# Reordering the products ahead of the chunk inverse and the copies behind it in a gated delta rule mixer

### Which function is being tuned?

```python
def rms_norm(x, gain=None):
    xf = x.astype(jnp.float32)
    y = xf * lax.rsqrt(jnp.mean(xf * xf, axis=-1, keepdims=True) + RMS_EPS)
...
def gated_delta_rule(q, k, v, g, beta):
    """S_t = a_t (I - b_t k_t k_t^T) S_{t-1} + b_t k_t v_t^T ; o_t = S_t^T q_t / sqrt(dk).
    q, k (B,H,T,dk) L2-normed; v (B,H,T,dv); g (B,H,T) log-decay; beta (B,H,T).
    Chunked: within-chunk WY form via unit lower-triangular solve, scan across chunks."""
    b_, h, t, dk = q.shape
    dv = v.shape[-1]
    c = GDN_CHUNK
    n = t // c
    q = (q * dk ** -0.5).reshape(b_, h, n, c, dk)
    k = k.reshape(b_, h, n, c, dk)
    v = v.reshape(b_, h, n, c, dv)
    beta = beta.reshape(b_, h, n, c)
    g = lax.cumsum(g.reshape(b_, h, n, c), axis=3)
    idx = jnp.arange(c)
    strict = idx[:, None] > idx[None, :]
    causal = idx[:, None] >= idx[None, :]
    gdiff = g[..., :, None] - g[..., None, :]
    dec_strict = jnp.exp(jnp.where(strict, gdiff, -jnp.inf))
    dec_causal = jnp.exp(jnp.where(causal, gdiff, -jnp.inf))
    kb = k * beta[..., None]
    lower = jnp.einsum('bhnid,bhnjd->bhnij', kb, k) * dec_strict
    tri = jnp.eye(c, dtype=lower.dtype) + lower
    rhs = jnp.concatenate([v * beta[..., None], kb * jnp.exp(g)[..., None]], axis=-1)
    sol = lax.linalg.triangular_solve(tri, rhs, left_side=True, lower=True, unit_diagonal=True)
    u, w = sol[..., :dv], sol[..., dv:]
    qk_intra = jnp.einsum('bhnid,bhnjd->bhnij', q, k) * dec_causal
    g_last = g[..., -1]
    q_dec = q * jnp.exp(g)[..., None]
    k_dec = k * jnp.exp(g_last[..., None] - g)[..., None]
    xs = tuple(jnp.moveaxis(a, 2, 0) for a in (u, w, qk_intra, q_dec, k_dec, g_last))

    def step(state, inp):
        u_n, w_n, a_n, q_n, k_n, gl_n = inp
        v_new = u_n - jnp.einsum('bhcd,bhde->bhce', w_n, state)
        o_n = jnp.einsum('bhcd,bhde->bhce', q_n, state) + jnp.einsum('bhij,bhje->bhie', a_n, v_new)
        state = state * jnp.exp(gl_n)[..., None, None] + jnp.einsum('bhcd,bhce->bhde', k_n, v_new)
        return state, o_n

    s0 = jnp.zeros((b_, h, dk, dv), q.dtype)
    _, o = lax.scan(step, s0, xs)
    return jnp.moveaxis(o, 0, 2).reshape(b_, h, t, dv)

def stick_breaking_attention(q, k, v):
    """A[t,s] = sigmoid(z_ts) * prod_{s<j<t} (1 - sigmoid(z_tj)), s < t; o_t = sum_s A[t,s] v_s.
    q, k, v (B,H,T,d); swept over 128-query blocks."""
    b_, h, t, d = q.shape
    nb = t // SB_BLOCK
    scale = d ** -0.5
    qb = jnp.moveaxis(q.reshape(b_, h, nb, SB_BLOCK, d), 2, 0)
    kpos = jnp.arange(t)

    def block(args):
        q_i, i = args
        z = jnp.einsum('bhqd,bhkd->bhqk', q_i, k) * scale
        qpos = i * SB_BLOCK + jnp.arange(SB_BLOCK)
        mask = kpos[None, :] < qpos[:, None]
        log_fail = jnp.where(mask, jax.nn.log_sigmoid(-z), 0.0)
        later = lax.cumsum(log_fail, axis=3, reverse=True) - log_fail
        a = jnp.where(mask, jnp.exp(jax.nn.log_sigmoid(z) + later), 0.0)
        return jnp.einsum('bhqk,bhkd->bhqd', a, v)

    o = lax.map(block, (qb, jnp.arange(nb)))
    return jnp.moveaxis(o, 0, 2).reshape(b_, h, t, d)
```

### What was edited?

The products k kᵀ and k qᵀ now stand next to each other, behind both rounds of attention scores; they are written to banks 2 to 5 and wait until VectorE has taken all the scores. On VectorE the masked matrices `LT` and `AT` are formed behind `vb` and the second round of scores. GpSimd's product of q with its decay comes after level 1 and no longer after level 2. Behind the loop, one split of weights (`split_lo` of the second half of a slot) stands ahead of the copy of `wT` and no longer behind the first state; the first copy into `vn` stands behind the last exponents; and TensorE waits for `wT` and the decayed q ahead of the scan. In the norm, a square root of a constant ahead of the squares is left out.

```diff
--- before.py
+++ after.py
@@ -642,7 +642,6 @@
                 spread(pe, r, 2, xr, rx)
 
             def act_root(act):
-                act.activation(stat[:, 54:55], cst("one"), ACT.Sqrt)
                 for u, tiles in enumerate(UNITS):
                     act.wait_ge(*updated.at(u + 1))
                     if u >= 2:
@@ -1978,7 +1977,7 @@
 
                 def later_sums(h0):
 
-                    pe.wait_ge(*ats.at(1))
+                    pe.wait_ge(*vbs.at(1))
                     pe.wait_ge(*spd.at(h0 // 4 + 1))
                     if h0:
 
@@ -2025,14 +2024,19 @@
                 pe.wait_ge(*tk.at(2))
                 pe.wait_ge(*tka.at(2))
                 scores(0)
-                pe.wait_ge(*ktk.at(1))
-                for i in range(8):
-                    mm = pe.matmul(square(0, i), k8[:, i, :], kbT[:, i, :], start=True, stop=True)
-                mm.then_inc(*l0.one())
+                pe.wait_ge(*kbs.at(1))
                 transposes(pe, lambda i: v8[:, i, :], 8, 6, kvt)
                 pe.wait_ge(*zr.at(4))
                 scores(4)
-
+                pe.wait_ge(*zr.at(8))
+                for i in range(8):
+                    mm = pe.matmul(square(2, i), k8[:, i, :], kbT[:, i, :], start=True, stop=True)
+                mm.then_inc(*l0.one())
+                for i in range(8):
+                    mm = pe.matmul(square(4, i), k8[:, i, :], q8[:, i, :], start=True, stop=True)
+                mm.then_inc(*a0.one())
+
+                pe.wait_ge(*ktk.at(1))
                 pe.wait_ge(*ctd.at(1))
                 for i in range(8):
                     mm = pe.transpose(square(0, i), CT[0][:, i, :], ident)
@@ -2042,17 +2046,12 @@
                     pe.wait_ge(*ctd.at(v + 1))
                     if v == 1:
 
-                        pe.wait_ge(*zr.at(8))
+                        pe.wait_ge(*ats.at(1))
                     for g in range(2):
                         pe.wait_ge(*tup.at(2 * (v - 1) + g + 1))
                         for i in range(4 * g, 4 * g + 4):
                             mm = pe.matmul(square(2, i), CT[v % 2][:, i, :], T_[:, i, :], start=True, stop=True)
                         mm.then_inc(*wps.one())
-                    if v == 1:
-                        pe.wait_ge(*vbs.at(1))
-                        for i in range(8):
-                            mm = pe.matmul(square(6, i), k8[:, i, :], q8[:, i, :], start=True, stop=True)
-                        mm.then_inc(*a0.one())
                     for g in range(2):
                         pe.wait_ge(*wsb.at(2 * (v - 1) + g + 1))
                         pe.wait_ge(*uup.at(2 * (v - 1) + g + 1))
@@ -2074,15 +2073,14 @@
                     mm = pe.matmul(square(4, i), kg[:, i, :], U_[:, i, :], start=True, stop=True)
                 mm.then_inc(*wp_.one())
                 later_sums(6)
+                pe.wait_ge(*wts.at(1))
+                pe.wait_ge(*qds.at(1))
                 for n in range(4):
                     m, r = n // 2, n % 2
                     rows, old = slice(64 * r, 64 * r + 64), states[n % 2]
                     if n:
 
                         pe.wait_ge(*sts.at(n))
-                        if n == 1:
-                            pe.wait_ge(*wts.at(1))
-                            pe.wait_ge(*qds.at(1))
                         for h in range(4):
                             mm = pe.matmul(PS[rows, 0, h * P:(h + 1) * P], wT[:, 2 * h + m, rows], old[:, h, :],
                                            start=True, stop=True)
@@ -2152,13 +2150,15 @@
                 order(dve.tensor_tensor(hm(kg), hm(bank2(0)), cols("beg"), ALU.mult))
                 dve.tensor_tensor(hm(kdec), hm(bank2(0)), cols("ed"), ALU.mult).then_inc(*ktk.one())
                 scores_masked(0)
-                dve.wait_ge(*l0.at(1))
-                dve.wait_ge(*dce.at(1))
-                dve.tensor_tensor(LT, decT, bank2(0), ALU.mult).then_inc(*lts.one())
                 dve.wait_ge(*kvt.at(4))
                 dve.tensor_tensor(hm(vb), hm(bank2(6)), cols("beta"), ALU.mult).then_inc(*vbs.one())
                 scores_masked(4)
 
+                dve.wait_ge(*l0.at(1))
+                dve.wait_ge(*dce.at(1))
+                dve.tensor_tensor(LT, decT, bank2(2), ALU.mult).then_inc(*lts.one())
+                dve.wait_ge(*a0.at(1))
+                dve.tensor_tensor(AT, decT, bank2(4), ALU.mult).then_inc(*ats.one())
                 eye = ident.unsqueeze(1).broadcast_to((P, 4, P))
                 dve.wait_ge(*ctd.at(1))
                 dve.wait_ge(*c0t.at(1))
@@ -2176,25 +2176,25 @@
                         dve.wait_ge(*wup.at(2 * (v - 1) + g + 1))
                         dve.wait_ge(*uup.at(2 * (v - 1) + g + 1))
                         dve.tensor_tensor(U_[:, h, :], U_[:, h, :], four(g), ALU.subtract).then_inc(*uup.one())
-                    if v == 1:
-                        dve.wait_ge(*a0.at(1))
-                        dve.tensor_tensor(AT, decT, bank2(6), ALU.mult).then_inc(*ats.one())
                     if v in (2, 3):
                         softplus(v - 2)
                     if v >= 4:
                         exponents(2 * v - 8)
                 exponents(4)
                 split_lo(dve, slots[0], (0,))
-                u4, v4 = hm(u), hm(vn)
-                dve.wait_ge(*us.at(1))
-                dve.tensor_copy(v4[0:64, :, 0, :], u4[0:64, :, 0, :]).then_inc(*vns.one())
+                dve.wait_ge(*up_.at(1))
+                split_lo(dve, slots[0], (1,))
                 dve.wait_ge(*wp_.at(1))
                 dve.tensor_copy(wT, bank2(4)).then_inc(*wts.one())
                 exponents(6)
+                u4, v4 = hm(u), hm(vn)
+                dve.wait_ge(*us.at(1))
                 for n in range(4):
                     m, r = n // 2, n % 2
                     rows = slice(64 * r, 64 * r + 64)
-                    if n:
+                    if n == 0:
+                        dve.tensor_copy(v4[rows, :, m, :], u4[rows, :, m, :]).then_inc(*vns.one())
+                    else:
                         dve.wait_ge(*vps.at(n))
                         dve.tensor_tensor(v4[rows, :, m, :], u4[rows, :, m, :],
                                           PS[rows, 0, :].rearrange("p (h t) -> p h t", h=4), ALU.subtract).then_inc(*vns.one())
@@ -2204,7 +2204,6 @@
                         old, new, kv = states[n % 2], states[1 - n % 2], PS[:, 1, :].rearrange("p (h t) -> p h t", h=4)
                         if n == 0:
                             dve.tensor_copy(new, kv).then_inc(*sts.one())
-                            split_lo(dve, slots[0], (1,))
                         else:
                             for h in range(4):
                                 t = 64 * r + 63
@@ -2239,7 +2238,7 @@
                             pool.wait_ge(*wps.at(2 * (v - 2)))
                     pool.tensor_tensor(CT[v % 2], LT, cst(f"level{v}").unsqueeze(1).broadcast_to((P, 8, P)),
                                        ALU.mult).then_inc(*ctd.one())
-                    if v == 2:
+                    if v == 1:
 
                         pool.wait_ge(*a0.at(1))
                         pool.wait_ge(*egd.at(1))
```

### What does the profiler show before the change?

How to read it: one execution, slowest core, us unless ns; L and a number is a source line. 1 busy time by engine, 2 the same in 40 slices (tenths; PEclk the granted TensorE clock), 3 DMA queues, 4 the chain that set the end, 5 groups by cost and what they waited for, 6 DMA issues and landing times.

```text
span 1563.2 us, 28157 instructions
## 1 busy us (share of the span) xinstructions
PE 1494.6 (96%) x12014; PEld 1469.9 (94%) x12014; DVE 1090.8 (70%) x1469; ACT 751.6 (48%) x1019; POOL 406.2 (26%) x391
## 2 busy tenths in 40 slices
PE   3999899999899999999899899999999999999998
PEld 3999899999899999999899889999999999999998
DVE  7877697798456587799675666766468667465544
ACT  3546355434546455534577345444354344454432
POOL 0123020496120120297000311200429412220022
PEclk7998799999899989999799998999989999999999
DMA  9773469797252449799243014877537665456640
GB/s 393 314 293 118 173 261 347 287 343 285 84 195 101 154 179 362 291 341 341 89 182 108 1 57 162 297 295 270 189 137 295 217 240 208 170 190 216 223 181 28
DMA packets 47211, 336.69 MB, mean 215 GB/s; under 512 B 5360, under 2 KB 5744, under 8 KB 6768
## 3 DMA queue, kind: packets, MB, share of 16 engines
q1 hardware_dynamic: 46224, 333.03, 57.0%
q10 hardware_dynamic: 864, 1.87, 0.3%
HBM read 333.83 MB, written 1.05 MB: 214 GB/s over the span
## 4 chain that ended last, share of the span: by engine, by line
PE 83%; POOL 9%; DVE 4%; issue 2%; ACT 1%; DMA 1%; POOLq 0%; ACTq 0%; DVEq 0%
PE PS L543 51%; PE PS L848 14%; POOL acts_hi_lo L770 4%; POOL acts_hi_lo L772 4%; PE PS L615 3%; PE PS L787 3%; PE PS L1087 1%; PE PS L623 1%; DVE ring L449 1%; DMA arena<-in_x_dram 1%; PE PS L2049 1%; PE PS L2386 1%; PE PS L1473 1%; PE PS L2064 1%; DVE spare L670 1%
## 5 line engine op out<-in xcount | busy, mean ns | idle before, releaser
L438 DVE TENSOR_TENSOR weights_hi_lo<-ring,weights_hi_lo 128x1024 fp32r<-128x1024 f32 x426 | 551.3, 1318 | 271.2 <-ACT weights_hi_lo L429 270.0
L429 ACT ACTIVATE weights_hi_lo<-ring 128x1024 fp32r<-128x1024 f32 x426 | 444.6, 1058 | 475.3 <-PE PS L543 271.0
L543 PE MATMUL PS<-hi,weights_hi_lo 128*128 128x256 f32 x3456 | 561.8, 285 | 14.8 <-ACT hi L659 12.1
L543 PEld LDWEIGHTS PS<-hi,weights_hi_lo 128*128 128x128 f32 x3456 | 480.2, 193 | 18.1 <-issue 14.5
L848 PE MATMUL PS<-acts_hi_lo,weights_hi_lo 128*128 128x256 f32 x3168 | 376.9, 281 | 1.3 <-DVE weights_hi_lo L438 1.1
L848 PEld LDWEIGHTS PS<-acts_hi_lo,weights_hi_lo 128*128 128x128 f32 x3168 | 375.6, 188 | 2.0 <-issue 1.3
L543 PE MATMUL PS<-lo,weights_hi_lo 128*128 128x256 f32 x1728 | 349.2, 284 | 0.0
L770 POOL CAST acts_hi_lo<-arena 128x256 fp32r<-128x256 f32 x142 | 132.6, 934 | 806.0 <-PE PS L848 438.7
L543 PEld LDWEIGHTS PS<-lo,weights_hi_lo 128*128 128x128 f32 x1728 | 270.3, 192 | 0.0
L449 DVE CUSTOM_DVE_ANT_0 ring<-ring,cond 128x1024 f32<-128x1024 f32 x192 | 253.3, 1358 | 0.0
L772 POOL TENSOR_TENSOR acts_hi_lo<-arena,acts_hi_lo 128x256 fp32r<-128x256 f32 x142 | 170.1, 1198 | 11.4
(11 more groups left out here) (362 smaller groups left out, 1123.3 us busy)
## 6 DMA issues: line engine op xcount, KB each, us to landing
ring<-in_stream_dram SPq DMA_DIRECT2D x313, 1024.0 KB, 4.9
constS<-in_const_dram SPq DMA_DIRECT2D x1, 1856.0 KB, 8.7
cond<-in_rows_dram SPq DMA_DIRECT2D x2, 512.0 KB, 5.2
arena<-in_x_dram ACTq DMA_DIRECT2D x1, 1024.0 KB, 11.2
smallS<-in_small_dram SPq DMA_DIRECT2D x1, 883.0 KB, 13.0
out_dram<-arena ACTq DMA_DIRECT2D x2, 256.0 KB, 2.5
out_dram<-arena SPq DMA_DIRECT2D x2, 256.0 KB, 2.9
constS<-in_const_dram SPq DMA_DIRECT2D x1, 320.0 KB, 14.3
```

Of the source, the lines that this page charges most:

```text
L429: act.activation(wsp[:, g % 2, 0, at:at + HALF], ring[:, n % RING, at:at + HALF], ACT.Copy).then_inc(*ready.one())
L438: dve.tensor_tensor(wsp[:, g % 2, 1, at:at + HALF], ring[:, n % RING, at:at + HALF], wsp[:, g % 2, 0, at:at + HALF].bitcast(F32), ALU.subt ...
L543: mm = pe.matmul(o, lhs, rhs, start=k + g + j == 0, stop=k == KD - 1 and j == 2, skip_group_check=True)
```

### How fast was the old version?

| what | before |
|---|---|
| median of 3 runs | 1567.85 us (1564.95 to 1569.84) |
| the profiled execution's own time | 1564.95 us |
| its span in the profile | 1563.2 us |
| mean granted TensorE clock | 0.953 of full |
| busy: TensorE matmul, VectorE, ScalarE, GpSimd | 96%, 70%, 48%, 26% |
| chain that ended last: TensorE, GpSimd, VectorE | 83%, 9%, 4% |
| granted clock at 845 to 862, 862 to 875, 875 to 905 us | 1.00, 0.87, 1.00 |
| granted clock at 905 to 925, 925 to 945, 945 to 970 us | 1.00, 1.00, 0.80 |
| square root of a constant (L645) | 8 instructions, with 3 table loads of 1283 ns |

### What happened to the run time?

New time over old: 1.0084, so slower.

The kernel after takes 1583.48 us (median; 1578.76 to 1583.88) where the kernel before took 1568.84 us (1564.95 to 1569.97): a ratio of 1.0084, 95% interval 1.0063 to 1.0104, or 9.9 to 16.3 us more. These are medians of four executions; over all 25 recorded executions of the kernel after, the median is 1581.36 us. The profiled execution, at 1575.45 us, is the shortest of the 25. Its span is 1573.7 us, 10.5 us over the span before, so its trace shows where these 10.5 us lie and not what the longer executions lose beyond them.

What follows compares the result with a forecast made beforehand. No engine is full in the mixer; a chain of waits passing between engines bounds it. Head +3.0, tail +2.6 and norms +0.3 sum to +5.9 us, so 1573.8 us, range 1569.0 to 1578.5 with 8 chances in 10.

Steps and rivals of the forecast that it cites:

- The later start of the loop: Mixer's head: k kᵀ waits for the second scores, so LT, the levels and the loop's first product come 5.1 us later.
- The gain in the loop's first round: Inverse's loop: k qᵀ leaves the first round, counted as 1.9 us less, and the clock as 0.2 us less.
- the 3.0 us that the forecast had for the head: Mixer's head: later start less the first round's gains, +5.1 - 1.9 - 0.2 = +3.0 us.
- GpSimd's earlier product of q stays off the path.: Mixer's loop: moving GpSimd's product of q earlier was claimed to stay off the path; no separate size given.
- The lower clock: Loop's first product may find full clock, worth 1.7 us; lost again if TensorE's waits move the lower clock onto k kᵀ.
- The tail: Ahead of the scan: its first product waits for split, wT, exponents and first v_new copy, +2.6 us, not given back.
- The norms: Norms: three table loads of 1.28 us move behind the squares and mostly hide beside the sums, +0.3 us.

### Why was the prediction right about the direction and wrong about the size?

The forecast was 1573.8 us, 5.9 us more than before, with a range to 1578.5. Measured were 1583.48 us, a ratio of 1.0084 (1.0063 to 1.0104): slower, as forecast, but 9.9 to 16.3 us so.

- **The main cause.** Most of the loss arises in the head, that is ahead of the inverse's loop and in its first round: with this part of the change alone the kernel took 1.0046 of before (1.0031 to 1.0061). k kᵀ now waits for both rounds of attention scores, so the loop starts 4.92 us later, and the gain that should have paid for part of it was lost: GpSimd's product of q, moved ahead of level 2, runs beside a VectorE subtraction that reads two SBUF operands. That subtraction took 2.89 us instead of 0.68. With this one line put back, the whole change took 1576.45 us, ratio 1.0050 (1.0035 to 1.0065), which lies inside the forecast's range. The intervals of the two kernels touch, but the stall stands in all three traces with the overlap and in none of the five without. Behind the loop, in the tail, a split of weights and the copy into v_new's first chunk moved in VectorE's order; that adds 2.4 us ahead of the scan and 1.6 us of half clock behind that wait.
- **The later start of the loop (forecast 5.1 us).** Right: 4.92 us. The second scores end earlier, because LT moved behind them, and k kᵀ follows at once.
- **The gain in the loop's first round (forecast 2.1 us: 1.9 for k qᵀ leaving it, 0.2 for the clock).** This is the step that failed. In the profiled execution the round grew from 8.85 to 10.70 us, a loss of 1.85. With the head alone and the product of q left behind level 2 it took 5.68 us. With the old head and the new tail it took 7.47 us at full clock; so k qᵀ's leaving is worth 1.79 us, as sized, and 1.4 us of the 8.85 were half clock in the one execution traced before, a part that another execution need not have. The head alone with the product left behind level 2 took 1.0018 of before (0.9998 to 1.0037), or -0.3 to +5.8 us, which holds the 3.0 us that the forecast had for the head; its mixer ended 1.74 us later in the trace. With the product moved as well the head alone took 1.0046 (1.0031 to 1.0061).
- **"GpSimd's earlier product of q stays off the path."** Wrong, and the cause of the step above. It was stated without a row. Level 2 did come in time or nearly so: with the product held until U was formed, the second round waited only 0.27 us for it, and the kernel took 1.0053 (1.0034 to 1.0072). What the forecast left out is what VectorE does in the same 2.35 us. The Trainium skill, page "SBUF — State Buffer", section "SBUF: two separate sides", says that GpSimd and VectorE share a pair of SBUF ports as an exclusive lock, and that a VectorE instruction with two SBUF inputs that starts second has to wait out a GpSimd instruction that reads SBUF. The trace agrees: 2.89 us beside GpSimd's product (871.54 to 873.89), which had started 0.01 us before, and 0.68 us with no GpSimd work beside it. The Trainium skill, page "SBUF — State Buffer", section "Who interferes with whom", says that a VectorE instruction with at most one SBUF input, outside the two-port modes, does not contend with GpSimd. Here too the trace agrees: forming AT, which reads PSUM and SBUF, took 1.22 us in the middle of GpSimd's 3.95 us.
- **The lower clock.** The forecast counted it as a chance to win 1.7 us in the loop and did not price it in the tail. In the profiled executions half clock cost an estimated 1.7 us of TensorE's work in the mixer before and 5.1 us after. In the tail TensorE waited 2.34 us, worked on at a granted clock of 1.00 and then fell to 0.50, which is 1.2 of 2.4 GHz, and 8 products took 1.91 us for 1.04. That happened with the tail of the change alone as well, and not where the wait was filled with products that nobody reads; with all waits filled the whole kernel took 1.0056 (1.0036 to 1.0076). The Trainium skill, page "TensorE: Matmul & The Clock Gate", section "What's actually happening", has the two levels and says that activity sets them; the rows of the tail agree. Those of the head leave it open, as one and the same code there showed half clock in one execution and full clock in another.
- **The tail (forecast 2.6 us).** The wait was sized rightly, 2.41 us: the split, the copy of wT, the exponents and the first copy into v_new stand in VectorE's queue ahead of the scan. Nothing gave it back, as forecast: with the waits filled the scan took 15.64 us from its first product to the output product, as before. The 1.6 us of half clock behind the wait were missing from the sum.
- **The norms (forecast 0.3 us).** Too small: the table load of 1.28 us did hide beside the sums for the most part, but 0.2 and 0.6 us stuck out in two of the three norms.

What stays open is the size of the clock's part in the measured times. At full clock the traces give 8.5 us: 3.1 for the later start less k qᵀ's leaving, 2.2 for the stall, 2.4 for the tail's wait and 0.8 for the norms. The ratio is worth 13.2 us (9.9 to 16.3). In the two traces the mixer ended 10.77 us later, 3.1 more than the 7.7 us of these that lie in it, about the 5.1 less 1.7 us of half clock. But half clock differed from trace to trace: it cost 1.7 us in the head of the kernel before and nothing in the same head with the new tail, and 3.4 us in the head of the whole change with the product of q put back. The traced execution of the kernel after was its shortest, so what the longer ones lose is not seen. Added up by their measured ratios, the head with its overlap (1.0046) and the tail (1.0013, interval 0.9998 to 1.0027), with the norms (0.8 us in the trace), make 10.0 us, at the lower end of the measured interval.

### What carries over to other kernels?

When an instruction of GpSimd is moved, list what VectorE runs in its new place, and look for instructions with two SBUF operands: here one that started 0.01 us later waited for the whole GpSimd instruction. A semaphore that let VectorE go first, or another place in GpSimd's order, took the kernel from 1.0084 of before to 1.0053 and 1.0050; the semaphore cost 0.27 us of waiting in the next round. A later start is worth what it moves on the chain, but the waits that it leaves on TensorE are to be priced twice, once as time and once as the chance of slower products behind them. A gain that hangs on one round of a loop should be checked against every engine in that round, not against the one that is relieved.

### What did the runs show of the hardware?

- A VectorE instruction that is held up by GpSimd shows as a long instruction and not as idle time: 2.89 us of busy time for 0.68 us of work. Only the wait of TensorE behind it (2.19 us) shows as one.
- It goes the other way too. In the kernel before, one of GpSimd's masks began while a VectorE softplus step with two SBUF operands was still running, and took 2.38 us; the masks with no such step beside them took 1.99 to 2.00. The same mask took 2.38 to 2.39 in the other traces. The step and the mask:

```profile
883.61 1.75 DVE L2129 SCALAR_TENSOR_TENSOR later<-heads,later 128x1536 f32<-128x1536 f32 x1
...
884.84 2.38 POOL L2240 TENSOR_TENSOR arena<-arena,constS 128x1024 f32<-128x1024 f32 x1 [3.42 <-PE PS L2049]
```

- The clock did not fall within the wait but after work had gone on: in the tail TensorE resumed at 919.47, had 1.00 from 920 to 922 and 0.50 from 922 on; with the tail of the change alone it resumed at 915.96, had 1.00 from 916 to 918 and 0.50 from 918 to 920. How long after differed: with the product of q put back, the 8 products right behind the same wait already took 1.42 us, where they took 1.13 in these two.
